# A block inverse by halves: 64-row, 64-column products in the eight DeltaNet heads

## The chip, the cores and the metric

The kernel runs on one core of a Trainium2 chip. The metric is the device time of one execution in microseconds (us), the median of several runs. The matrix engine is called PE here (its weight loads PEld), the vector engine DVE, the scalar engine ACT, GpSimd POOL, and the engine that issues loads SP.

## The reference, cut to what matters

The kernel is one transformer layer over 256 tokens with 1024 channels: an attention branch, a gated delta rule branch and a memory branch, mixed by gates, and after them a layer that gathers 128 expert rows for each token. The change touches the delta rule alone. For each of 8 heads and each chunk of the sequence it solves a unit lower triangular system:

```python
lower = jnp.where(strict, jnp.einsum('bhncd,bhnmd->bhncm', k_beta, k) * decay, 0.0)
a_mat = lower + jnp.eye(C, dtype=f32)
sol = lax.linalg.triangular_solve(a_mat, rhs, left_side=True, lower=True, unit_diagonal=True)
```

The reference works in chunks of 64 tokens. The kernel takes chunks of 128 (so two, NC = 2, for the 256 tokens) and builds the inverse of the 128 x 128 triangular matrix itself.

## The kernel before

The inverse is built by doubling. `BT[:, s, :]` holds, transposed, the part of the lower triangle that level s joins: inside each diagonal block of size 2^(s+1), the lower left quarter. `X` is the inverse of the diagonal blocks found so far, and `XT` its transpose. A level computes Y = B X and then X = X - X Y. With LEVELS = 7, level 0 needs no product, and levels 1 to 6 have two products each: the Y product (L1784) into PSUM bank 4, which DVE copies to `Y` (L1190), and the Z product (L1804) into bank 3, which DVE subtracts from `X` (L1208). Both chunks lie side by side, so tiles are 128 x 256 and each product is two matmuls of 128 x 128 by 128 x 128. Up to level 5 (WIDE), DVE turns `X` into `XT` (L1188); at level 6 PE turns it (L1780) and DVE copies it (L1185). Level 6 computes the transposed result alone: Z has `Y` as weights (L1806) and DVE subtracts it from `XT` (L1210). Until level 5 is done, `X` is zero outside the two 64 x 64 diagonal blocks of each chunk; only level 6 fills the lower left 64 x 64 block.

The values here are plain f32. A plain f32 matmul stands in the trace as two records, each with a weight load of its own; a matmul of the one-pass kind (fp32r) stands as one.

PE runs its stream in the order in which it is written. Between the steps of the inverse `fill(n)` puts n steps of the input projections of the next head, each of three one-pass matmuls of 128 weight columns by 256 columns (L1618 to L1620, called fill below). FILLS = (8, 3, 2, 3, 2): 2 steps stand between Y and Z, and 3 between Z and the next level's Y. The rest of the 64 steps of a head's eight weight tiles follows at the end of the head. Level 2 has the transposes of the attention probabilities behind its Y product (L1788 to L1790), level 4 the attention output (L1794, L1795).

Around the inverse DVE has the causal convolution of the next head (L1126), placed between the copy of `Y` and the subtraction at levels 2 to 5. ACT splits weight tiles into a high part (L582), POOL makes the low part (L962) and the masks `BT` (L977).

Seven heads run in a loop, the eighth behind it. Four memory heads, the branch products, the output projection and the gather of the experts follow.

Of the kernel before, what the change touches and what calls it, by code (L numbers as in the profile page):

```python
# [11 lines left out]
ALU = mybir.AluOpType  # L12
# [3 lines left out]
P = 128  # L16
T = 256
# [5 lines left out]
MEM_HEADS = 4  # L23
EPS = 1e-6
LEVELS = 7


WIDE = 5
# [86 lines left out]
def hybrid_layer(nc, cst_d, where, x_d, mem_d, rows, w_in, in_tiles, a_log, dt_bias, ffn_g, w_kv, kv_tiles, branch_tiles, w_out,  # L115
                 w_q, keys1, keys2, peer_uv, out_d):
    with ExitStack() as ctx:
# [44 lines left out]
        ps = ctx.enter_context(nc.psum_tensor("ps", [P, 8, 512], F32))  # L162
# [12 lines left out]
        def carve(n):  # L175
            a = taken[0]
            taken[0] += n
            assert taken[0] <= ARENA, taken[0]
            return words(a, n)
# [58 lines left out]
        HT = 2 * T  # L238
# [9 lines left out]
        BT = carve(LEVELS * T).rearrange("p (s n) -> p s n", s=LEVELS)  # L248
# [13 lines left out]
        AT = carve(384)  # L262
        X = carve(T)
        XT = carve(T)
        Y = carve(T)
        dv = carve(T)
        vp = carve(T)
        vn = carve(T)
# [770 lines left out]
        def _(dve):  # L1039
            def done(name):  # L1040
                return names[name].sem
# [56 lines left out]
            for table in (cos, sin):  # L1098
                for i, gain in enumerate((R_MQ, R_MK)):
                    part = table[:, i * T:(i + 1) * T]  # L1100
# [52 lines left out]
            def head(h, last=False):  # L1153
                b0, b1 = (small[:, bass.ds(h + (136 + 8 * c), 1)] for c in range(NC))

                on(dve, "decay_masked", h)
                on(dve, "kq_dots0", h)
                dve.scalar_tensor_tensor(out=LT[:, 0:T], in0=ps[:, 4, 0:T], scalar=b0, in1=Dm[:, 0:T], op0=ALU.mult, op1=ALU.mult)
                on(dve, "kq_dots1", h)
                dve.scalar_tensor_tensor(out=LT[:, T:384], in0=ps[:, 5, 0:P], scalar=b1, in1=Dm[:, T:384],  # L1160
                                         op0=ALU.mult, op1=ALU.mult).then_inc(done("LT_ready"), 1)

                on(dve, "scores", h)
                dve.tensor_tensor(sm, ps[:, 6, 0:384], mask, ALU.add).then_inc(done("masked"), 1)
                on(dve, "masked", h)
                dve.tensor_reduce(mx[:, 0:1], sm[:, 0:P], AX.X, ALU.max)
                dve.tensor_reduce(mx[:, 1:2], sm[:, P:384], AX.X, ALU.max).then_inc(done("maxes"), 1)

                dve.scalar_tensor_tensor(out=AT[:, 0:T], in0=ps[:, 4, T:HT], scalar=float(HD) ** -0.5, in1=Dm[:, 0:T],
                                         op0=ALU.mult, op1=ALU.mult)  # L1170
                dve.scalar_tensor_tensor(out=AT[:, T:384], in0=ps[:, 5, P:T], scalar=float(HD) ** -0.5, in1=Dm[:, T:384],
                                         op0=ALU.mult, op1=ALU.mult).then_inc(done("AT_ready"), 1)
                on(dve, "maxes", h)
                dve.tensor_scalar(mx[:, 2:4], mx[:, 0:2], -float(HD) ** -0.5, None, ALU.mult).then_inc(done("negmax"), 1)

                two = lambda a: a.rearrange("p (c j) -> p c j", c=NC)
                idb = ident[:, None, :].to_broadcast([P, NC, P])
                on(dve, "B_made", h * LEVELS)
                dve.tensor_tensor(two(XT), idb, two(BT[:, 0, :]), ALU.subtract)
                on(dve, "lvlZ", h * LEVELS)  # L1180
                dve.tensor_tensor(two(X), idb, two(ps[:, 3, 0:T]), ALU.subtract).then_inc(done("lvlX"), 1)
                for s in range(1, LEVELS):
                    if s > WIDE:
                        on(dve, "lvlT", h * (LEVELS - 1 - WIDE) + (s - 1 - WIDE))
                        dve.tensor_copy(XT, ps[:, 3, T:HT])  # L1185
                    elif s > 1:
                        on(dve, "lvlX", h * LEVELS + (s - 1))
                        dve.transpose(XT, X).then_inc(done("XT_turned"), 1)  # L1188
                    on(dve, "lvlY", h * (LEVELS - 1) + (s - 1))
                    dve.tensor_copy(Y, ps[:, 4, 0:T]).then_inc(done("lvlYc"), 1)  # L1190
                    if s == 1:

                        on(dve, "probs", h)
                        dve.reciprocal(mx[:, 6:8], mx[:, 4:6]).then_inc(done("psums"), 1)
                    if s == 2 and not last:
                        convolve(h + 1, "conv0", 1)
                    if s == 3 and not last:
                        convolve(h + 1, "conv0", 2)
                    if s == 4 and not last:
                        convolve(h + 1, "conv0", 3)  # L1200
                        convolve(h + 1, "conv0v", 1)
                    if s == 5 and not last:
                        convolve(h + 1, "conv0v", 2)
                        convolve(h + 1, "conv0v", 3)
                        convolved(h + 1)
                    on(dve, "lvlZ", h * LEVELS + s)
                    if s < LEVELS - 1:
                        ins = dve.tensor_tensor(X, X, ps[:, 3, 0:T], ALU.subtract)  # L1208
                    else:
                        ins = dve.tensor_tensor(XT, XT, ps[:, 3, T:HT], ALU.subtract)  # L1210
                    ins.then_inc(done("lvlX"), 1)

                if not last:
                    dn_parts(h + 1)
                on(dve, "sol0", h)
                dve.tensor_copy(vp[:, 0:P], ps[:, 4, 0:P]).then_inc(done("vp0"), 1)
                dve.tensor_scalar(vn[:, 0:P], ps[:, 4, 0:P], b0, None, ALU.mult)
                on(dve, "cross", h)
                dve.tensor_tensor(w1, dv[:, P:T], ps[:, 3, 0:P], ALU.subtract).then_inc(done("w1_ready"), 1)
                if not last:  # L1220
                    att_parts(h + 1)
                on(dve, "sol1", h)
                dve.tensor_scalar(vn[:, P:T], ps[:, 4, 0:P], b1, None, ALU.mult).then_inc(done("vn_ready"), 1)
                if not last:
                    rotate(h + 1)
                    normed(h + 1)
# [34 lines left out]
            two = lambda a: a.rearrange("p (i t) -> p i t", i=2)  # L1261
# [308 lines left out]
        def _(pe):  # L1570
            def done(name):
                return names[name].sem
# [176 lines left out]
            def head(h, last=False):  # L1749
# [25 lines left out]
                for s in range(1, LEVELS):  # L1775
                    on(pe, "B_made", h * LEVELS + s)
                    on(pe, "lvlX", h * LEVELS + (s - 1))
                    if s > WIDE:
                        for c in range(NC):
                            ins = pe.transpose(ps[:, 3, T + c * P:T + (c + 1) * P], X[:, c * P:(c + 1) * P], ident)  # L1780
                        ins.then_inc(done("lvlT"), 1)
                    for c in range(NC):
                        a, b = c * P, (c + 1) * P
                        ins = pe.matmul(ps[:, 4, a:b], BT[:, s, a:b], X[:, a:b], start=True, stop=True)  # L1784
                    ins.then_inc(done("lvlY"), 1)
                    if s == 2:
                        on(pe, "pnorm", h)
                        pe.transpose(ps[:, 5, 0:P], pr[:, 0:P], ident)  # L1788
                        pe.transpose(ps[:, 5, P:T], pr[:, P:T], ident)
                        pe.transpose(ps[:, 5, T:384], pr[:, T:384], ident).then_inc(done("p_turned"), 1)  # L1790
                    if s == 4:
                        on(pe, "pT_ready", h)
                        on(pe, "vtok_kept", h)
                        pe.matmul(ps[:, 6, 0:T], vtok[:, 0:P], pT[:, 0:T], start=True, stop=False, skip_group_check=True)  # L1794
                        pe.matmul(ps[:, 6, P:T], vtok[:, P:T], pT[:, T:384], start=False, stop=True,  # L1795
                                  skip_group_check=True).then_inc(done("att_out"), 1)
                    fill(FILLS[2])
                    on(pe, "lvlYc", h * (LEVELS - 1) + (s - 1))
                    if 1 < s <= WIDE:
                        on(pe, "XT_turned", h * (WIDE - 1) + (s - 2))  # L1800
                    for c in range(NC):
                        a, b = c * P, (c + 1) * P
                        if s < LEVELS - 1:
                            ins = pe.matmul(ps[:, 3, a:b], XT[:, a:b], Y[:, a:b], start=True, stop=True)  # L1804
                        else:
                            ins = pe.matmul(ps[:, 3, T + a:T + b], Y[:, a:b], XT[:, a:b], start=True, stop=True)  # L1806
                    ins.then_inc(done("lvlZ"), 1)
                    fill(FILLS[3])

# [257 lines left out]
```

## Time and profile before

| what | us |
|---|---|
| median of 3 runs (lowest to highest) | 1212.28 (1211.66 to 1216.48) |
| the profiled execution's own time | 1212.86 |
| its span, first to last instruction | 1211.1 |
| the heads, roughly | 100 to 370 of the span |
| one head in the loop | 35.53 |

A row of the profile is a group of instructions (line, engine, operation, what is written and read, shapes, count) with its busy time and the mean of one, or, in a timeline, the start and the length of a run of like instructions. The length that the profile gives a matmul is modelled and longer than the pace at which matmuls follow one another, since they are pipelined; the pace is read from starts.

### The profile page before, as it was taken

The page shows a single profiled execution, that of the slowest core. Times are in us where ns is not written, and L with a number is a line of the kernel's source. Part 1 is how long each engine was busy: PE and PEld are TensorE (multiplying, and loading weights), DVE is VectorE, ACT ScalarE, POOL GpSimd, SP SyncE. Part 2 cuts the span into 40 slices and gives each one's busy share as a digit, 9 for nine tenths or more (in the row PEclk, how much of TensorE's full clock was granted, in tenths as well). Part 3 has the DMA queues.
Part 4 walks back from the last instruction along what each step waited for, and adds up shares of the span by engine and source line. Part 5 has one row for each costly group of instructions (what it writes and reads, how often), then busy time and mean ns, then how long its engine had stood idle before and what let it go on. Part 6 is the DMA issues. An engine that isn't in the chain of part 4 may idle for free.

```text
span 1211.1 us, 17118 instructions
## 1 busy us (share of the span) xinstructions
PE 1077.0 (89%) x5253; PEld 742.5 (61%) x5253; DVE 722.8 (60%) x1726; ACT 528.0 (44%) x1045; POOL 618.8 (51%) x448
## 2 busy tenths in 40 slices
PE   8998999999999999999978879779788797887776
PEld 5878999999998999975524335234243252342232
DVE  5626666666653222236867666766676667666656
ACT  4555666666667776513332333233323332332221
POOL 3377776667774665832443444434344344344342
PEclk9999999999999999999999999999999999999999
DMA  7343333333332444966999999999999999999997
GB/s 260 115 153 125 121 110 121 116 119 123 118 129 100 140 139 139 340 266 271 397 423 420 421 421 421 421 421 420 422 422 422 421 422 421 422 421 422 421 421 320
DMA packets 61157, 355.22 MB, mean 293 GB/s; under 512 B 7999, under 2 KB 8510, under 8 KB 27198
## 3 DMA queue, kind: packets, MB, share of 16 engines
q0 software_dynamic: 36864, 268.45, 53.4%
q1 hardware_dynamic: 24254, 86.27, 20.5%
q8 instruction: 21, 0.34, 0.1%
q14 instruction: 18, 0.15, 0.0%
HBM read 353.65 MB, written 1.05 MB: 293 GB/s over the span
## 4 chain that ended last, share of the span: by engine, by line
PE 54%; DMA 29%; issue 6%; ACT 5%; POOL 2%; DVE 2%; DVEq 0%; POOLq 0%; ACTq 0%; SPq 0%
DMA top<-peer_uv_dram,route 16%; PE ps L1973 12%; DMA front<-peer_uv_dram,route 11%; PE ps L1618 8%; PE ps L1619 8%; PE ps L1620 8%; PE ps L1939 4%; PE ps L1924 2%; PE ps L1784 2%; POOL split L962 2%; PE ps L1804 2%; DMA front<-branch_tiles_dram 1%; ACT top L899 1%; ACT split L582 1%; PE ps L1885 1%
## 5 line engine op out<-in xcount | busy, mean ns | idle before, releaser
L1973 PE MATMUL ps<-top 128*128 128x512 f32 x632 | 294.3, 604 | 86.8 <-ACT top L899 86.8
L962 POOL TENSOR_TENSOR split<-front,split 128x1024 fp32r<-128x1024 f32 x123 | 297.4, 2432 | 144.4 <-ACT split L582 144.2
L1012 POOL DMA_INDIRECT top<-peer_uv_dram,route x160 | 175.1, 1094 | 239.3 <-PE ps L1973 231.2
L1973 PEld LDWEIGHTS ps<-top 128*128 128x128 f32 x632 | 114.0, 189 | 254.6 <-ACT top L899 147.7
L1398 DVE CUSTOM_DVE_ANT_0 top<-top,scratch 128x1024 f32<-128x1024 f32 x160 | 195.9, 1225 | 118.4 <-DMA top<-peer_uv_dram,route 118.3
L1618 PE MATMUL ps<-split 128*128 128x256 f32 (+1 forms) x768 | 241.5, 314 | 6.2 <-POOL split L962 2.9
L1619 PE MATMUL ps<-split 128*128 128x256 f32 (+1 forms) x768 | 224.6, 292 | 0.0
L1620 PE MATMUL ps<-split 128*128 128x256 f32 (+1 forms) x768 | 224.6, 292 | 0.0
L899 ACT ACTIVATE top<-cst,route 128x128 f32<-128x128 f32 x254 | 88.1, 394 | 258.5 <-DVE route L1406 257.0
L582 ACT ACTIVATE split<-front 128x1024 fp32r<-128x1024 f32 x128 | 133.5, 1057 | 114.9 <-PE ps L1620 85.3
L1618 PEld LDWEIGHTS ps<-split 128*128 128x128 f32 x768 | 147.1, 191 | 13.7 <-issue 5.3
L1619 PEld LDWEIGHTS ps<-split 128*128 128x128 f32 x768 | 147.1, 192 | 3.7 <-issue 1.0
L1620 PEld LDWEIGHTS ps<-split 128*128 128x128 f32 x768 | 146.6, 191 | 2.8
L1973 PE MATMUL ps<-front,top 128*128 128x512 f32 x256 | 124.0, 607 | 24.5 <-ACT top L899 24.4
L1012 POOL DMA_INDIRECT front<-peer_uv_dram,route x64 | 65.8, 1028 | 130.1 <-PE ps L1973 95.3
L1398 DVE CUSTOM_DVE_ANT_0 front<-front,scratch 128x1024 f32<-128x1024 f32 x64 | 78.3, 1224 | 39.7 <-DMA front<-peer_uv_dram,route 39.6
L1973 PEld LDWEIGHTS ps<-front,top 128*128 128x128 f32 x256 | 46.8, 190 | 87.0 <-issue 46.4
L895 ACT ACTIVATE route<-route 128x2 f32<-128x2 f32 x127 | 25.9, 204 | 167.8 <-DVE route L1398 167.5
L1939 PEld LDWEIGHTS ps<-scratch,branch_part 128*128 128x128 f32 x288 | 50.3, 190 | 19.3 <-issue 14.3
L1939 PE MATMUL ps<-scratch,branch_part 128*128 128x256 f32 (+1 forms) x288 | 61.1, 357 | 0.3 <-DVE scratch L1485 0.3
L1973 PE MATMUL ps<-scratch,top 128*128 128x512 f32 x128 | 60.7, 597 | 0.0
L1398 DVE CUSTOM_DVE_ANT_0 scratch<-scratch 128x1024 f32<-128x1024 f32 x32 | 39.2, 1225 | 30.2 <-DMA scratch<-peer_uv_dram,route 30.2
(298 smaller groups left out, 1575.8 us busy)
## 6 DMA issues: line engine op xcount, KB each, us to landing
front<-in_tiles_dram SPq DMA_DIRECT2D x80, 512.0 KB, 3.3
front<-branch_tiles_dram SPq DMA_DIRECT2D x24, 512.0 KB, 3.4
front<-in_w_in_dram SPq DMA_DIRECT2D x8, 512.0 KB, 4.5
front<-in_w_mem_kv_dram SPq DMA_DIRECT2D x8, 512.0 KB, 3.6
front<-kv_tiles_dram SPq DMA_DIRECT2D x8, 512.0 KB, 4.2
top<-in_w_out_dram SPq DMA_DIRECT2D x8, 512.0 KB, 5.5
rest<-peer_w_q_by_head_dram SPq DMA_DIRECT2D x3, 1024.0 KB, 8.9
gate_part<-peer_w_q_by_head_dram SPq DMA_DIRECT2D x3, 1024.0 KB, 14.7
```

Of the source, the lines that this page charges most:

```text
L582: act.activation(halves[slot(kind, i)][:, 0], raw[slot(kind, i)], ACT.Copy).then_inc(hi_ready, 1)
L895: act.activation(gelu[c][:, a:b], acts[c][:, a:b], ACT.Gelu_apprx_tanh).then_inc(names["gelu"].sem, 1)
L899: act.activation(diag[:, k % 8, :], ident, ACT.Copy, scale=coef[c][:, k:k + 1]).then_inc(names["diag"].sem, 1)
L962: pool.tensor_tensor(halves[slot(kind, i)][:, 1], raw[slot(kind, i)], halves[slot(kind, i)][:, 0], ALU.subtract).then_inc(lo_ready, 1)
L1012: pool.indirect_dma_start(rows_uv[k % RING], None, peer_uv, bass.IndirectOffsetOnAxis(ap=idx[c][:, k:k + 1], axis=0)).then_inc(s_row[k % R ...
L1398: dve.tensor_tensor_reduce(out=row, in0=row, in1=h2[:, c, :], scale=1.0, scalar=0.0, op0=ALU.mult, op1=ALU.add, accum_out=acts[c][:, k:k + ...
L1618: pe.matmul(dst, lhs[0], rhs[0], start=first, stop=False)
L1619: pe.matmul(dst, lhs[0], rhs[1], start=False, stop=False)
L1620: return pe.matmul(dst, lhs[1], rhs[0], start=False, stop=last)
L1784: ins = pe.matmul(ps[:, 4, a:b], BT[:, s, a:b], X[:, a:b], start=True, stop=True)
L1939: ins = pe.matmul(ps[:, 6 + i, a:b], wq[par][:, k, i * P:(i + 1) * P], h2T[:, k, a:b], start=(k == 0), stop=(k == KT - 1))
L1973: ins = pe.matmul(ps[:, 2 * c + half, :], diag[:, k % 8, :], rows_uv[k % RING][:, D + half * 512:D + (half + 1) * 512], start=False, stop= ...
```

## The change

Levels 1 to 5: each chunk's Y and Z are made by two matmuls, one for each 64 x 64 diagonal block. The weights are 64 columns wide (all 128 rows), the moving operand is 64 columns, and the result goes to PSUM partitions 0 to 63 or 64 to 127, columns of the chunk packed to 64. `Y` becomes 128 x 128 for both chunks, and its copy with it. The subtraction becomes two instructions of 64 partitions with 2 x 64 elements each. Level 6: only the lower half of Y is computed (one matmul for each chunk), and Z is one matmul for each chunk, of 64 weight columns by 64 columns, into partitions 0 to 63; the subtraction is one instruction of 64 partitions. The waits, the fill and everything else stay.

```diff
-        Y = carve(T)
+        Y = carve(P)
...
-                    dve.tensor_copy(Y, ps[:, 4, 0:T]).then_inc(done("lvlYc"), 1)
+                    dve.tensor_copy(Y, ps[:, 4, 0:P]).then_inc(done("lvlYc"), 1)
...
-                        ins = dve.tensor_tensor(X, X, ps[:, 3, 0:T], ALU.subtract)
+                        for part in range(2):
+                            a, b = part * HALF, (part + 1) * HALF
+                            ins = dve.tensor_tensor(two(X)[a:b, :, a:b], two(X)[a:b, :, a:b], two(ps[a:b, 3, 0:P]), ALU.subtract)
                     else:
-                        ins = dve.tensor_tensor(XT, XT, ps[:, 3, T:HT], ALU.subtract)
+                        ins = dve.tensor_tensor(two(XT)[0:HALF, :, HALF:P], two(XT)[0:HALF, :, HALF:P], two(ps[0:HALF, 3, T:T + P]),
+                                                ALU.subtract)
...
                     for c in range(NC):
-                        a, b = c * P, (c + 1) * P
-                        ins = pe.matmul(ps[:, 4, a:b], BT[:, s, a:b], X[:, a:b], start=True, stop=True)
+                        for part in range(2) if s < LEVELS - 1 else (1,):
+                            rows_, of = part * HALF, c * P + (part * HALF if s < LEVELS - 1 else 0)
+                            ins = pe.matmul(ps[rows_:rows_ + HALF, 4, c * HALF:(c + 1) * HALF],
+                                            BT[:, s, c * P + rows_:c * P + rows_ + HALF], X[:, of:of + HALF], start=True, stop=True)
...
                     for c in range(NC):
-                        a, b = c * P, (c + 1) * P
+                        a, b = c * HALF, (c + 1) * HALF
                         if s < LEVELS - 1:
-                            ins = pe.matmul(ps[:, 3, a:b], XT[:, a:b], Y[:, a:b], start=True, stop=True)
+                            for part in range(2):
+                                rows_ = part * HALF
+                                ins = pe.matmul(ps[rows_:rows_ + HALF, 3, a:b], XT[:, c * P + rows_:c * P + rows_ + HALF], Y[:, a:b],
+                                                start=True, stop=True)
                         else:
-                            ins = pe.matmul(ps[:, 3, T + a:T + b], Y[:, a:b], XT[:, a:b], start=True, stop=True)
+                            ins = pe.matmul(ps[0:HALF, 3, T + a:T + b], Y[:, a:b], XT[:, c * P + HALF:(c + 1) * P], start=True, stop=True)
```

## Rows read from the trace of the kernel before

**Rows 1.** The page: busy time of each engine, and PE's in 40 slices

```profile
PE 1077.0 (89%) x5253; PEld 742.5 (61%) x5253; DVE 722.8 (60%) x1726; ACT 528.0 (44%) x1045; POOL 618.8 (51%) x448
...
PE   8998999999999999999978879779788797887776
```

**Rows 2.** Busy time by stretch, one head of the loop

```profile
core 0: us, PE busy (x) PEld busy (x) DVE busy (x) ACT busy (x) POOL busy (x), PEclk, DMA share, GB/s
136.05:171.58 35.53, 35.53 (x283) 34.29 (x282) 22.85 (x51) 23.33 (x40) 25.19 (x17) 1.00 0.34 117
```

**Rows 3.** The chain that ended last, pieces of one head: start, us, what

```profile
142.33 0.45 PE ps L1784 x4
143.49 0.59 PE ps L1804 x4
...
146.96 0.45 PE ps L1804 x4
...
152.76 0.52 PE ps L1806 x4
...
165.78 0.86 PE ps L1755 x2
```

**Rows 4.** Groups of PE by line and shape, whole span

```profile
L1784 PE MATMUL ps<-rest,scratch 128*128 128x128 f32 x192 | 29.4, 275 | 1.4 <-DVE rest L1181 1.4
L1804 PE MATMUL ps<-rest 128*128 128x128 f32 x160 | 26.4, 288 | 0.0
L1806 PE MATMUL ps<-rest 128*128 128x128 f32 x32 | 5.5, 293 | 0.0
```

**Rows 5.** Timeline of PE, the narrowest moving operand and what follows it

```profile
22.47 3.64 PE L1611 MATMUL ps<-wba,scratch 128*128 128x16 f32 x32
25.95 0.42 PE L1838 MATMUL ps<-cst,scratch 128*128 128x128 f32 x2
```

**Rows 6.** Timeline of one head, all engines: levels 3, 4 and 6

```profile
142.81 0.42 DVE L1190 COPY rest<-ps 128x256 f32<-128x256 f32 x1 [0.62 <-PE ps L1784]
...
143.21 0.28 PE L1620 MATMUL ps<-split 128*128 128x256 f32 x1
...
143.36 0.52 PEld L1804 LDWEIGHTS ps<-rest 128*128 128x128 f32 x4
...
143.83 0.36 PE L1618 MATMUL ps<-split 128*128 128x256 f32 x1
...
144.11 0.42 DVE L1208 TENSOR_TENSOR rest<-rest,ps 128x256 f32<-128x256 f32 x1
...
144.87 0.54 PEld L1784 LDWEIGHTS ps<-rest,scratch 128*128 128x128 f32 x4
...
146.68 0.28 PE L1620 MATMUL ps<-split 128*128 128x256 f32 x1
...
146.80 0.61 PE L1804 MATMUL ps<-rest 128*128 128x128 f32 x4
147.16 0.36 PE L1618 MATMUL ps<-split 128*128 128x256 f32 x1
...
147.37 0.28 PE L1619 MATMUL ps<-split 128*128 128x256 f32 x1
...
147.60 0.28 PE L1618 MATMUL ps<-split 128*128 128x256 f32 x1
...
152.48 0.28 PE L1620 MATMUL ps<-split 128*128 128x256 f32 x1
...
153.04 0.36 PE L1618 MATMUL ps<-split 128*128 128x256 f32 x1
```

**Rows 7.** Groups of DVE by line and shape, 100 to 372 us

```profile
L1190 DVE COPY rest<-ps 128x256 f32<-128x256 f32 x48 | 20.4, 425 | 27.0 <-PE ps L1784 26.8
...
L1219 DVE TENSOR_TENSOR rest<-rest,ps 128x128 f32<-128x128 f32 x8 | 2.3, 288 | 2.7 <-PE ps L1814 2.7
...
L1216 DVE COPY rest<-ps 128x128 f32<-128x128 f32 x8 | 2.3, 284 | 0.9 <-PE ps L1811 0.9
```

More of the change, by code:

```diff
@@ L25 @@
 LEVELS = 7
+HALF = P // 2
 WIDE = 5
```

## The prediction

> **What bounds the kernel now.** I read the page first, then the heads by stretch, then the chain, then the timeline of one head. The page shows PE as the busiest engine over the first third, where the change lies [rows 1]. By stretch it is plainer: a head in the loop lasts 35.53 us and PE is busy for 35.53 us of it, at full clock, while DVE, ACT and POOL have 22.9, 23.3 and 25.2 us and the transfers take a third of the queues' time [rows 2]. So a head lasts as long as PE's stream is, and nothing else in it matters unless PE waits for it. PE does wait, in slivers that a modelled matmul length covers up: the chain has the four records of a Y product in 0.45 us and those of a Z product in 0.45 us where PE comes late, but in 0.59 us at levels 3 and 5 and 0.52 us at levels 1 and 6, where it stands before the copy of Y (one of each is shown) [rows 3]. The reader is to see two things: microseconds are won or lost only through the pace of PE's records and these slivers, and what one head gains or loses comes eight times and reaches the end undiminished, since the stages behind the heads start from their results.
>
> **What is removed and added on PE.** Each f32 matmul is two records. Before, a head has 24 matmuls of the inverse, 48 records (24 at L1784, 20 at L1804, 4 at L1806; the counts 192, 160 and 32 of [rows 4] over 8 heads). After, levels 1 to 5 have 8 matmuls each and level 6 has 4: 44 matmuls, 88 records. The columns that stream are the same in levels 1 to 5 (twice the matmuls, half as wide) and half in level 6. So all hangs on what a record of 64 by 64 costs, and no record in this trace has fewer than 127 weight columns. From rows at full width: four records of 128 moving columns take 0.45 us, 0.1125 each, and two of 512 columns 0.86 us, 0.43 each [rows 3]. The straight line through them is 0.83 ns for a column and 7 ns fixed, which makes 60 ns for 64 columns. Before, 48 x 0.1125 = 5.40 us a head; after, 88 x 0.060 = 5.28 us. That is -0.12 us a head, -1.0 us in all.
>
> The bound above: 32 records of only 16 moving columns still took 25.95 - 22.47 = 3.48 us, 0.109 each [rows 5]. The stream is not what holds them, so it is either the load of 128 weight columns or something owed to each record whatever its width. If it is the first, it halves with 64 weight columns and the 60 ns stand. If the second, 88 records cost 9.59 us, +4.19 a head, +33.5 us in all. The bound below: the two halves use different columns of the array and could run side by side. Then the 80 records of levels 1 to 5 cost 30 ns each and the 8 of level 6 cost 60, together 2.88 us: -2.52 a head, -20.2 us in all. I take 60 ns, because load and stream both halve.
>
> **The borders between full and half width.** This is the term I hold to decide the sign. Each product of the inverse stands between fill at full width, so a head has 12 groups of half-width records, 24 borders, 192 in the kernel. Today a group's first weight load is issued under the matmul in front, and a border costs nothing: round a four-record product that need not wait for a copy, the last fill record in front starts at 146.68 and the second behind it at 147.37, 0.69 us apart, and that is 4 x 0.1125 and two fill records of 0.12 (two of those lie between 147.37 and 147.60) [rows 6]. Whether loads still slip under matmuls when the columns are grouped differently no row shows. From below, a border costs 0. If the load behind a border is not hidden, it costs a full load of about 0.109 [rows 5] on the way out, and half of that, 0.055, on the way in: 0.08 on the mean, 192 x 0.08 = 15.7 us. From above, the new group waits until the old matmul has left the array: a matmul is in flight for 0.275 us [rows 4] but keeps the pace for only 0.1125, so 0.163 more, 0.245 in all, 192 x 0.245 = 47 us. I take 0.08, since of the three it is nearest to a row, that of the load (half in, whole out), and since I think some loss likelier than none; both ends stay in the range.
>
> On this the Trainium skill, "TensorEngine Tiling (Array Packing)", section Tiling Modes, Key Properties, says that changing the tiling mode, and not merely the tile, drains the TensorE. By that rule a border costs the upper end just worked out, and the kernel would go to 1255 us; by the row with no lost time at a border between the two f32 kinds, all of full width, it would cost nothing and give 1208. This trace has no border between modes and decides neither.
>
> **What goes away on DVE.** The copy of Y has 256 columns and takes 0.425 us; a 128-column copy from PSUM takes 0.284 [rows 7], 0.14 shorter. At level 3 the copy begins at 142.81 and ends at 143.23, and PE issues the load of Z at 143.36. From the last fill record in front to the first behind is 143.21 to 143.83, 0.62 us, against 0.48 at level 4 (146.68 to 147.16), where PE has the attention output in between: 0.14 lost [rows 6]. Level 5 has the same loss, level 6 0.56 against 0.48 (152.48 to 153.04), so 0.08, and level 1 as much as level 6 [rows 3, 6]. Together 0.44 a head; the shorter copy covers all of it. That gives -3.5 us over eight heads; it would be nothing if something else is late at the same places. Levels 2 and 4 have no such loss to give.
>
> **What is added on DVE.** The subtraction becomes two instructions of 128 elements. The nearest row is 0.288 for one [rows 7], so 0.58 against 0.42, +0.16. At level 3 it starts at 144.11 and ends at 144.53; PE needs its result for the load at 144.87 [rows 6]. With 0.13 for the signal (the copy above: 143.23 to 143.36) the slack is 0.21, and 0.16 fits into it: cost 0. It is near the edge: at an end 0.05 later in each of levels 1 to 4 it would be 1.6 us. At level 5 the convolution goes ahead of it; it starts 0.14 earlier with the shorter copy and ends as before. Without this cover (no fill behind Z) the 0.16 would be paid 40 times, 6.4 us. At level 6 the subtraction shrinks to one of 0.29.
>
> **The sum.** -1.0 - 3.5 + 15.7 = +11.2 us against the profiled execution's own time of 1212.86, which is 0.58 above the median of the runs. On the median's scale, 1212.3 + 11.2 = 1223.5 us.
>
> **The rivals.**
> 1. Slower by borders of about 0.03 to 0.16 us each, halves in turn: the forecast, 1213 to 1239. Chance 0.38.
> 2. Borders cost nothing, halves in turn: 1212.3 - 4.5 = 1207.8, with the edge of the subtraction and a few ns a record 1204 to 1212. For it: the f32 and the one-pass kind alternate today without loss. This ends on the other side of the forecast; it decides as soon as a border costs less than 4.5 / 192 = 0.023 us. Chance 0.24.
> 3. The two halves of a pair run side by side: 1212.3 - 20.2 - 3.5 = 1188.6 without a border cost, 1204 with 0.08 for each. Against it: each record brings its own weight load, and the loads of one instruction stand between the streams of the two. Range 1186 to 1206. Chance 0.18. The same page of the Trainium skill, "TensorEngine Tiling (Array Packing)", section Performance Considerations, offers two-fold column tiling for a left free dimension of 64 or less; it does not bear on the numbers above.
> 4. Each record costs 0.109 whatever its width: 1212.3 + 33.5 - 3.5 = 1242. For it: the 16-column rows. Chance 0.08.
> 5. Each border waits for the array to empty: 1212.3 - 4.5 + 47 = 1255. Chance 0.12. This is the page's rule on modes taken in full.
> That the halves don't come out as half-width records at all is possible; then 88 records of 0.109 is rival 4.
>
> **How the numbers follow.** The likeliest case gives 1223.5. Its own range is 1213 to 1239. The range of all reaches down into rival 3 and up past rival 4, leaving out its lower half and most of rival 5: 1198 to 1246. A measurement of this kernel tells about 0.5%, 6 us, from no change: 1206.2 to 1218.3. Faster: nearly all of rival 3 and a little of rival 2, 0.22. Same: most of rival 2 and the low end of the forecast, 0.28. Slower: the rest of the forecast and rivals 4 and 5, 0.50.
>
> **What would show it.** In the changed kernel's timeline: the pace of half-width records (60 ns is my step, 109 is rival 4, starts of a pair within a few ns are rival 3); at level 4, where no copy is waited for, the time from the last fill record in front of Z to the second behind it, 0.69 us now (8 x 0.06 + 0.24 and two borders: 0.88 for the forecast, 0.72 for rival 2, 1.2 for rival 5, 0.5 for rival 3); the load of Z at level 3 no longer behind the copy; a loop head of 36.9 us instead of 35.53. The prediction is wrong if the borders cost less than 0.023 or more than 0.2 us, or if the halves overlap.

## The result and the profile after

The changed kernel takes 1220.79 us (median of 6 runs, 1219.16 to 1222.72) against 1214.60 for the kernel before (6 runs on the same chips). The ratio of the runs is 1.0067, 95% interval 1.0054 to 1.0080: slower by about 8 us (the two medians by themselves are 6.2 us apart). The forecast was 1223.5 us, +11.2. The sign, the place and the size of the sum came out near; two of its three terms did not, as shown below. They missed in opposite directions.

The busy time by stretch, one head of the loop, answers to [rows 2]:

```profile
core 0: us, PE busy (x) PEld busy (x) DVE busy (x) ACT busy (x) POOL busy (x), PEclk, DMA share, GB/s
136.11:172.59 36.48, 36.48 (x322) 33.06 (x322) 22.91 (x55) 23.34 (x40) 25.19 (x17) 1.00 0.34 114
```

A head went from 35.53 to 36.48 us, and PE is still busy for all of it at full clock. 0.95 x 8 = 7.6 us, and the span grew by 7.8 (1211.1 to 1218.9): the heads hold the whole loss. The groups of the page say little more, since the modelled length of a matmul hides the pace; they show the shape and the count, and the shorter copy (to [rows 4] and [rows 7]):

```profile
L1789 PE MATMUL ps<-rest,scratch 128*64 128x64 f32 x352 | 21.6, 234 | 0.0
L1812 PE MATMUL ps<-rest 128*64 128x64 f32 x320 | 18.1, 234 | 0.0
L1191 DVE COPY rest<-ps 128x128 f32<-128x128 f32 x48 | 14.0, 292 | 25.5 <-PE ps L1789 25.5
L1815 PE MATMUL ps<-rest 128*64 128x64 f32 x32 | 3.6, 234 | 0.0
```

L1789 is now the Y product, L1812 Z of levels 1 to 5, L1815 Z of level 6, L1622 to L1624 the fill; 128*64 is the part of the array that is used. The counts are the 88 records a head of the prediction.

The timeline of level 4, the place that the prediction had named (to [rows 6]; start, length, what):

```profile
146.94 0.28 PE L1624 MATMUL ps<-split 128*128 128x256 f32 x1
...
147.15 0.31 PEld L1812 LDWEIGHTS ps<-rest 128*64 128x64 f32 x8
147.15 0.45 PE L1812 MATMUL ps<-rest 128*64 128x64 f32 x8
147.53 0.19 PEld L1622 LDWEIGHTS ps<-split 128*128 128x128 f32 x1
...
147.76 0.28 PE L1623 MATMUL ps<-split 128*128 128x256 f32 x1
```

From the last fill record in front (146.94) to the second behind it (147.76) are 0.82 us. Before it was 0.69; the forecast said 0.88, rival 2 0.72, rival 3 0.5. But look at the first load: it is issued at 147.15, 0.21 us after the fill matmul, and its eight loads lie within 0.31 us. Both are new. The same stretch at level 6, where the product has four records, all for the same half of the columns:

```profile
153.03 0.28 PE L1624 MATMUL ps<-split 128*128 128x256 f32 x1
153.24 0.31 PEld L1815 LDWEIGHTS ps<-rest 128*64 128x64 f32 x4
...
153.84 0.28 PE L1623 MATMUL ps<-split 128*128 128x256 f32 x1
```

Four records in one half take as long as eight in two halves: 0.81 us. So a record takes 58 ns of its half (experiments below give the slope), and the halves run side by side. Eight records then cost 0.234 us, and 0.82 - 0.24 (two fill records) - 0.234 leaves 0.34 us for two borders, 0.17 each.

The waits for the copy are gone. Level 3, to [rows 6]:

```profile
142.77 0.29 DVE L1191 COPY rest<-ps 128x128 f32<-128x128 f32 x1 [0.58 <-PE ps L1789]
...
143.34 0.28 PE L1624 MATMUL ps<-split 128*128 128x256 f32 x1
143.56 0.31 PEld L1812 LDWEIGHTS ps<-rest 128*64 128x64 f32 x8
```

The copy ends at 143.06. The load follows the fill matmul by 0.21 us (0.20 to 0.21 at the other borders into half width, level 4 among them), so nothing waits for the copy any more.

### The profile page after: what moved, and what is told of

Same layout as the page of the kernel before. It is cut to its first block, busy times and chain, and to the rows that moved or that the text cites. A ratio compares the mean times of both kernels' runs of the same rounds, so it can differ in the third digit from the quotient of the medians.

```text
span 1218.9 us, 17798 instructions
## 1 busy us (share of the span) xinstructions
PE 1086.2 (89%) x5573; PEld 733.2 (60%) x5573; DVE 717.5 (59%) x1766; ACT 528.1 (43%) x1045; POOL 622.8 (51%) x448
## 4 chain that ended last, share of the span: by engine, by line
PE 57%; DMA 28%; issue 6%; ACT 5%; DVE 2%; POOL 1%; DVEq 0%; POOLq 0%; ACTq 0%; SPq 0%
DMA top<-peer_uv_dram,route 16%; PE ps L1982 12%; DMA front<-peer_uv_dram,route 11%; PE ps L1622 11%; PE ps L1623 9%; PE ps L1624 9%; PE ps L1948 4%; PE ps L1789 1%; ACT top L900 1%; PE ps L1812 1%; PE ps L1933 1%; PE ps L1894 1%; DMA scratch<-peer_uv_dram,route 1%; ACT L896 1%; ACT L890 1%
## 5 line engine op out<-in xcount | busy, mean ns | idle before, releaser
L1622 PE MATMUL ps<-split 128*128 128x256 f32 (+1 forms) x768 | 243.2, 317 | 6.2 <-POOL split L963 3.0
L1624 PE MATMUL ps<-split 128*128 128x256 f32 (+1 forms) x768 | 224.7, 293 | 0.0
L1622 PEld LDWEIGHTS ps<-split 128*128 128x128 f32 x768 | 147.0, 191 | 19.2 <-issue 5.3
L1624 PEld LDWEIGHTS ps<-split 128*128 128x128 f32 x768 | 146.6, 191 | 2.8
```

The source lines that it names most:

```text
L1622: pe.matmul(dst, lhs[0], rhs[0], start=first, stop=False)
L1624: return pe.matmul(dst, lhs[1], rhs[0], start=False, stop=last)
```

## The experiments

Each was timed against the kernel before. "The changed kernel" is that of the change; a head is measured by the start of the same matmul in two heads running.

**1. The order of the halves.**

```diff
-                    for c in range(NC):
-                        for part in range(2) if s < LEVELS - 1 else (1,):
+                    for part in range(2) if s < LEVELS - 1 else (1,):
+                        for c in range(NC):
```

> The changed kernel with the matmuls of each product in another order: both chunks' upper halves first, then both lower halves (A0 A1 B0 B1 instead of A0 B0 A1 B1). Nothing else differs, and the result is the same. Theory one: the halves of a neighbouring pair run side by side because they use different columns of the array, two records in 58 ns. Then only A1 and B0 can overlap, a product takes three matmul times of 0.117 us instead of two, +0.117 x 10 products x 8 heads = +9.4 us over the changed kernel, near 1230 us, ratio to the kernel before 1.014 to 1.015. Rival: a half-width record costs 29 ns whatever stands beside it. Then the time stays that of the changed kernel, ratio 1.0067.

Measured: 1221.42 us, ratio 1.0070 (1.0053 to 1.0087); a head 36.55 us against 36.48. The order costs 7 ns a product, not 117. My reason for expecting more, that PE's stream must be in order A B A B for halves to overlap, is wrong. It does not follow that they don't overlap: the run left that open, as each half may be issued ahead on its own. Experiment 4 was made to decide it.

**2. Z at full width.** Packed `Y` allows Z in one matmul for each chunk with all 128 weight columns: no border, and the same result.

```diff
                         if s < LEVELS - 1:
-                            for part in range(2):
-                                rows_ = part * HALF
-                                ins = pe.matmul(ps[rows_:rows_ + HALF, 3, a:b], XT[:, c * P + rows_:c * P + rows_ + HALF], Y[:, a:b],
-                                                start=True, stop=True)
+                            ins = pe.matmul(ps[:, 3, a:b], XT[:, c * P:(c + 1) * P], Y[:, a:b], start=True, stop=True)
```

> The changed kernel with Z of levels 1 to 5 made by one full-width matmul for each chunk: weights XT of 128 columns, moving Y of 64 columns, the same packed result. Borders between full and half width fall from 24 to 14 a head. Theory one (a border costs 0.17 us): a Z product goes from 0.234 + 0.342 = 0.576 us to 4 records of 0.109 = 0.436 us, -0.14 x 5 x 8 = -5.6 us against the changed kernel, ratio to the kernel before about 1.002. Rival, the 0.08 us a border of the prediction with overlapping halves: a Z product goes from 0.39 to 0.44 us, +1.6 us, ratio 1.008. The pace of the records with 128 weight columns and 64 moving ones should be 0.109 us.

Measured: 1215.74 us, ratio 1.0027 (1.0012 to 1.0042), a head 35.89 us: -0.59 against the changed kernel where -0.70 was expected, and the rival's +0.2 a head is out. The timeline of this kernel at a Z product (L1810):

```profile
142.32 0.28 PE L1624 MATMUL ps<-split 128*128 128x256 f32 x1
142.44 0.55 PE L1810 MATMUL ps<-rest 128*128 128x64 f32 x4
...
143.00 0.28 PE L1623 MATMUL ps<-split 128*128 128x256 f32 x1
```

0.68 us from fill to fill, as with 128 moving columns before (0.69), and Z starts 0.12 us behind the fill matmul instead of 0.21. With 128 weight columns the pace stays at 0.112 us although half as many columns stream.

**3. More borders, and its control.** One fill step moved between the two chunks of Y; in the changed kernel and, as the control, in the kernel before.

```diff
+                        if c == 0 and s < LEVELS - 1:
+                            fill(1)
```

> The changed kernel with one step of the fill moved from the tail of the head to between the two chunks of the Y product, levels 1 to 5. The same instructions run, with 10 borders more in each head. Theory one, 0.17 us a border: +0.17 x 80 = +13.6 us over the changed kernel, near 1234 us, ratio to the kernel before 1.018. Rival, 0.08 us a border: +6.4 us, ratio 1.012. Rival, a loss that belongs to each product or matmul and not to the border: no change, 1.0067.

> Control for the last run: the kernel before, all at full width, with the same step of the fill moved from the tail of the head to between the two chunks of the Y product, levels 1 to 5. Both theories expect no change within 0.3%; if moving the step by itself costs or gains something, the last run is to be read against that.

Measured: 1253.39 us, ratio 1.0312 (1.0289 to 1.0336), and for the control 1235.83, ratio 1.0184 (1.0167 to 1.0201). The control missed both theories: moving five fill steps forward costs 3.1 us a head by itself. Its waits of PE, 100 to 372 us (engine and line, waited for, us in total, times, longest):

```profile
PE ps L1816 <- DVE rest L1216: 9.8, 7, 1.4
PE ps L1618 <- POOL split L962: 5.0, 7, 0.8
```

The steps were taken from the tail of the head. Each consumes an eighth of a weight tile sooner than POOL has split it, and the copy of the solution (L1216 on DVE) comes late. What makes it late stands in front of it in the control:

```profile
195.34 2.39 POOL L962 TENSOR_TENSOR split<-front,split 128x1024 fp32r<-128x1024 f32 x1 [2.79 <-ACT split L582]
195.97 2.04 DVE L1231 CAST squares<-scratch 128x512 fp32r<-128x512 f32 x1
...
198.65 0.28 DVE L1216 COPY rest<-ps 128x128 f32<-128x128 f32 x1
```

The same cast (L1231) takes 0.42 us in every loop head of the kernel before, where POOL's split of a tile starts behind it. Here it starts while POOL is at work, takes 2.04 us, and ends 0.3 us after POOL's instruction. With such side effects in both runs, the pair is read locally. In the kernel with more borders a Y product is now two groups of four records, two in each half:

```profile
141.23 0.28 PE L1624 MATMUL ps<-split 128*128 128x256 f32 x1
141.44 0.34 PE L1789 MATMUL ps<-rest,scratch 128*64 128x64 f32 x4
...
141.93 0.28 PE L1623 MATMUL ps<-split 128*128 128x256 f32 x1
142.04 0.28 PE L1624 MATMUL ps<-split 128*128 128x256 f32 x1
142.25 0.34 PE L1789 MATMUL ps<-rest,scratch 128*64 128x64 f32 x4
...
142.74 0.28 PE L1623 MATMUL ps<-split 128*128 128x256 f32 x1
```

141.23 to 141.93 and 142.04 to 142.74 are 0.70 us each, against 0.82 for eight records. Four records less are 0.12 us less, 58 ns a pair; the remaining 0.70 - 0.24 - 0.117 = 0.34 is there twice. The price belongs to the group, not to its matmuls: 0.17 us a border. In the whole, the ten borders and the change itself add 1.86 us a head to the control, where 1.7 + 0.95 = 2.65 was due; by its busy time PE stands idle 0.5 us less in it (1.7 against 2.2 us a head), so part of the price fell into waits that were there already. The starts show which two: at the copy of the solution the control has 2.11 us from fill to fill and the kernel with more borders 1.73, and at the second Y group of level 3 the control waits 0.38 us for a weight tile (0.84 us instead of 0.47) and the other does not. Together that is the missing 0.8. The whole taken by itself would fit 0.08 us a border as well (0.8 + 0.95 = 1.75), so the price of 0.17 rests on the starts.

**4. Both halves in the same columns.** The only change is where the lower half of Z is written, and from where its subtraction reads.

```diff
-                                ins = pe.matmul(ps[rows_:rows_ + HALF, 3, a:b], XT[:, ...
+                                ins = pe.matmul(ps[0:HALF, 3, part * P + a:part * P + b], XT[:, ...
```

> The changed kernel with both halves of Z (levels 1 to 5) written to PSUM partitions 0 to 63, in columns side by side, so that both use the same 64 columns of the array; the second subtraction reads them from there. Same result, same instructions, same widths, same borders. Theory: halves run side by side only in different columns of the array. Then the eight records of Z take 58 ns each in turn, 0.47 us instead of 0.234, +0.234 x 5 x 8 = +9.4 us over the changed kernel, ratio to the kernel before 1.014 to 1.015. Rival: a half-width record costs 29 ns by itself. Then nothing changes, 1.0067. The order of the halves moved nothing in the run before, so both were left open by it.

Measured: 1228.79 us, ratio 1.0143 (1.0128 to 1.0158), a head 37.61 us: +1.13 against the changed kernel, where 5 x 0.234 = 1.17 was expected. The rival falls. The timeline at level 1 of this kernel (L1813 is Z):

```profile
138.16 0.28 PE L1625 MATMUL ps<-split 128*128 128x256 f32 x1
138.38 0.68 PE L1813 MATMUL ps<-rest 128*64 128x64 f32 x8
138.99 0.39 PE L1623 MATMUL ps<-split 128*128 128x256 f32 x1
```

From Z's first record to the fill behind are 0.61 us, against 0.38 (147.15 to 147.53) with the halves in different columns. The columns of the array and the PSUM partitions written change together here, so the run does not tell which of the two makes the halves wait for each other.

**5. More cover for the copy.** The waits for the copy, tested in the kernel before by one constant.

```diff
-        FILLS = (8, 3, 2, 3, 2)
+        FILLS = (8, 3, 3, 3, 2)
```

> The kernel before with one constant changed: three steps of the fill between Y and Z instead of two (FILLS 8, 3, 3, 3, 2), the rest of the tail shorter by six steps. It tests the gain of the shorter copy by itself: PE waited for the copy of Y 0.44 us a head at levels 1, 3, 5 and 6. If these waits were real losses, the kernel gains 0.44 x 8 = 3.5 us, ratio 0.997. Rival: the waits move elsewhere (a weight tile not split in time, a chain that gets too long), ratio 1.000 or above.

Measured: 1232.74 us, ratio 1.0175 (1.0158 to 1.0192). The rival holds, far beyond its words. The waits at the products are gone, but PE waits for weight tiles (8.7 us in 13 waits) and for the copy of the solution:

```profile
PE ps L1618 <- POOL split L962: 8.7, 13, 1.1
PE ps L1814 <- DVE rest L1216: 6.7, 7, 1.0
```

The copy of the solution is late for the same reason as in experiment 3: the cast in front of it takes 1.61 us beside POOL's split. In the whole the run is inconclusive as a test of the term, since it moves the fill; by the starts the waits were real, since every Z product now has 0.69 us from fill to fill, where levels 3 and 5 had 0.825 before. Six steps of fill sooner cost 2.7 us a head, more than the change itself; only the five steps of experiment 3's control cost more, 3.1.

**6. Packed at full width.** `X` of levels 1 to 5 holds each row's own diagonal block in 64 columns for each chunk, so both products are one full-width matmul for each chunk with 64 moving columns, and the copy and the subtraction have 128 elements.

```diff
+                            ins = pe.matmul(ps[:, 4, c * HALF:(c + 1) * HALF], BT[:, s, a:b], Xp[:, c * HALF:(c + 1) * HALF], start=True, stop=True)
...
+                            ins = pe.matmul(ps[:, 3, c * HALF:(c + 1) * HALF], XT[:, a:b], Y[:, c * HALF:(c + 1) * HALF], start=True, stop=True)
...
+                    if s < WIDE:
+                        ins = dve.tensor_tensor(Xp, Xp, ps[:, 3, 0:P], ALU.subtract)
```

> A packed form at full width: for levels 1 to 5 X is kept as 128 rows by 64 columns for each chunk (each row holds its own diagonal block), both products are one matmul for each chunk with 128 weight columns and 64 moving columns, the copy of Y and the subtraction are one instruction of 128 elements each. No border between widths arises. Level 6 is that of the kernel before. Expected by theory one (record 0.109 instead of 0.1125, waits for the copy gone at levels 1, 3 and 5, 0.08 left at level 6): -0.14 - 0.35 = -0.49 us a head, -3.9 us, ratio to the kernel before 0.997. If the pace of a record with 128 weight columns fell with the moving columns, to 0.06, it would be -2.1 us a head more, ratio 0.983. Rival: the transposes, now two instructions of half the partitions, come late for Z and give the gain back, ratio 1.000 or above.

Measured: 1212.88 us, ratio 1.0003 (0.9989 to 1.0017), a head 35.57 us. The waits for the copy at levels 1, 3 and 5 are gone, but a new one stands before the transposes of level 6:

```profile
149.20 0.59 DVE L1222 TENSOR_TENSOR rest<-rest,ps 64x128 f32<-64x128 f32 x2 [0.23 <-DVE rest L1128]
...
149.51 0.28 PE L1635 MATMUL ps<-split 128*128 128x256 f32 x1
149.90 0.20 PEld L1795 LDWEIGHTS ps<-cst,rest 128*128 128x128 f32 x2 [0.32 <-issue]
```

The last subtraction, in two halves so that `X` is unpacked, begins late behind the convolution and ends at 149.79; PE's load follows at 149.90, 0.39 behind the fill matmul. What I had named, late transposes of `XT`, was not it. A second new wait stands at level 1. The packed `X` of level 0 is made by two instructions (L1185) instead of one, and PE's first Y product waits for them:

```profile
170.06 0.58 DVE L1185 TENSOR_TENSOR rest<-cst,ps 64x128 f32<-64x128 f32 x2
...
170.55 0.28 PE L1635 MATMUL ps<-split 128*128 128x256 f32 x1
...
170.75 0.41 PEld L1800 LDWEIGHTS ps<-rest,scratch 128*128 128x128 f32 x3
```

The load follows the fill matmul by 0.20 us instead of a few ns; from fill to fill this product has 0.87 us instead of 0.70.

**7. Two mends of the packed kernel.** First the last convolution step behind that subtraction; then level 6 packed too.

```diff
-                        convolve(h + 1, "conv0v", 3)
-                        convolved(h + 1)
...
                     ins.then_inc(done("lvlX"), 1)
+                    if s == 5 and not last:
+                        convolve(h + 1, "conv0v", 3)
+                        convolved(h + 1)
```

> The packed kernel with the last convolution step of the next head moved behind the subtraction of level 5. In the packed kernel PE waited 0.30 us a head before the transposes of level 6, since the subtraction in two halves stood behind that step. Theory: the wait goes, -0.30 x 8 = -2.4 us, a head of 35.26 us, ratio to the kernel before 0.997 to 0.998. Rival: the step comes too late for ACT and the gain is given back there.

> The last kernel with level 6 packed too, still at full width: Y from 64 moving columns for each chunk, its copy 128 columns; Z one matmul for both chunks, with the two packed Y as 128 weight columns and the two XT halves as 128 moving columns (of its four 64 x 64 results two are used); the subtraction two instructions of 64 x 64. It removes one matmul (two records of 0.112, -0.22 us a head) and the wait for the last full copy (0.08): a head of 34.96 us, -0.57 us a head against the kernel before, -4.6 us in all, ratio 0.996. Rival: two subtractions that read from other partitions come late for the next product, ratio 0.998 or above.

Measured: 1212.59 us, ratio 1.0004 (0.9993 to 1.0014), a head 35.43; and 1212.78 us, ratio 1.0007 (0.9992 to 1.0022), a head 35.55 where 34.96 was expected. The first took away the wait at level 6, and 0.16 us of the 0.30 came back elsewhere (35.43 us against the 35.26 expected). The trace shows where: behind the inverse, PE's load for the next product of the solution (L1833) now waits for a copy on DVE.

```profile
187.07 0.30 PEld L1833 LDWEIGHTS ps<-rest 128*128 128x128 f32 x2 [0.18 <-DVE rest L1231]
```

Read from fill to fill, this kernel wins 0.48 us a head against the kernel before (0.35 at Z of levels 1, 3 and 5, 0.04 at level 2, 0.09 at level 6) and loses 0.17 at the first Y product and 0.21 at this copy; 0.10 is left, which is what the head shows. In the second kernel the same wait is longer, and takes all that packing level 6 gave:

```profile
188.29 0.63 ACT L612 ACTIVATE scratch<-rest 128x512 f32<-128x512 f32 x1
...
188.96 0.43 DVE L1247 CAST squares<-scratch 128x512 fp32r<-128x512 f32 x1 [0.38 <-ACT scratch L612]
...
190.14 0.29 DVE L1232 COPY rest<-ps 128x128 f32<-128x128 f32 x1
...
190.49 0.30 PEld L1835 LDWEIGHTS ps<-rest 128*128 128x128 f32 x2 [0.60 <-DVE rest L1232]
```

DVE stands before the squares that ACT makes for the next head (L612), and behind that split (L1247) stands the copy that PE needs (L1232). The sooner the inverse is done, the longer it waits here.

**8. That copy ahead of the split.**

```diff
-                if not last:
-                    dn_parts(h + 1)
                 on(dve, "sol0", h)
                 dve.tensor_copy(vp[:, 0:P], ps[:, 4, 0:P]).then_inc(done("vp0"), 1)
                 dve.tensor_scalar(vn[:, 0:P], ps[:, 4, 0:P], b0, None, ALU.mult)
+                if not last:
+                    dn_parts(h + 1)
```

> The last kernel with one more move: DVE makes the copy for the solution (vp, vn) ahead of the split of the next head's squares, not behind it. In the last kernel PE waited 0.55 us a head for that copy, because DVE stood in front of the squares that ACT had not made yet: what the packed inverse saved was waited away there. Theory: the wait goes, a head of 35.0 us against 35.53 of the kernel before, -0.5 x 8 = -4.3 us, ratio 0.996 to 0.997. Rival: the split of the squares is now late for its own sum on PE (the two dn sums), the wait moves there, a head of 35.4 us or more and a ratio of 0.999 or above.

Measured: 1227.47 us, ratio 1.0111 (1.0094 to 1.0128), a head 37.26 at full clock. The rival, and more of it than I had priced:

```profile
PE ps L1752 <- DVE squares L1249: 14.7, 7, 2.1
```

PE's sum of the squares (L1752) waits 2.1 us in each of seven heads for a split that DVE now makes later. Coming later is only part of it:

```profile
193.25 2.55 POOL L964 TENSOR_TENSOR split<-front,split 128x1024 fp32r<-128x1024 f32 x1 [1.71 <-ACT split L584]
...
193.61 2.74 DVE L1249 TENSOR_TENSOR squares<-scratch,squares 128x512 fp32r<-128x512 f32 x1
```

DVE's step (L1249) takes 0.69 us in experiment 7's second kernel, where it starts before POOL's split. Here it starts 0.36 us behind POOL's start and takes 2.74: the 2.05 us more are the wait. At 0.69 us it would have ended at 194.30, just when PE runs out of other work (an estimate from these starts: PE's 2.1 us of idle time end at 196.41). No version here beats the kernel before; three packed ones equal it.

## Why the prediction came out as it did, step by step

**What bounds the kernel: right.** The loss is eight times that of one head, PE is the whole head, and nothing behind the heads gave it back or added much to it.

**The pace of half-width records: missed, and by much.** The step "I take 60 ns, because load and stream both halve" is right for one half of the columns: 58 ns. But the two halves run side by side, so a record of levels 1 to 5 costs 29 ns. The term is 10 products of 0.45 - 0.234 and two of level 6 with the same difference, -2.59 us a head, -20.7 us, where the sum had -1.0. Rival 3 named it with -20.2; what I held against it, that each instruction brings its own loads between its streams, does not hinder it. Experiment 4 shows it. The Trainium skill, "TensorEngine Tiling (Array Packing)", section Performance Considerations, offers two-fold column tiling for 64 columns or fewer, and here the trace agrees: 0.234 us for eight records in two halves, 0.23 more with both halves in the same columns.

**The borders: right in kind, half the size.** The sum had 0.08 us, for a load that is no longer hidden. Measured are 0.17, 24 x 8 x 0.171 = +32.8 us instead of +15.7. The trace shows in part what was left out. On the way in, the first load comes 0.21 us after the start of the last fill matmul, which keeps the pace for 0.12; so PE holds the load 0.09 us longer than that matmul streams, and only then loads. The load itself, an estimated 0.055 by the half of a full one, makes that 0.145, and 0.195 of the 0.34 are left for the way out, with its full load. By this estimate parts of both my bounds are paid: the unhidden load whole, and some 0.09 of the 0.163 us in flight. The rule that changing the tiling mode drains the TensorE (the Trainium skill, "TensorEngine Tiling (Array Packing)", section Tiling Modes, Key Properties) has the right direction; its full price by my upper bound was 0.245 a border, the trace has 0.17. The decision point of rival 2, 0.023 us, held only for halves in turn. With halves side by side a border may cost (20.7 + 4.2) / 192 = 0.13 us before the kernel gets slower, and it costs 0.17.

**The shorter copy: right, slightly larger.** The waits of 0.44 us a head went, and another 0.09 before the transposes of level 6, where the load had come late behind the convolution: -4.2 us instead of -3.5.

**The longer subtraction: right.** It takes 0.58 us and is covered everywhere.

**The sum.** -20.7 + 32.8 - 4.2 = +7.9 us, against a measured +7.6 in the heads. The forecast had -1.0 + 15.7 - 3.5 = +11.2. It landed near because 20 us of overlap that it held unlikely and 17 us of border that it left out cancel. That is luck: the forecast called itself wrong "if the halves overlap", and they do, so its mechanism was wrong. The combination stood in rival 3 alone, with 0.08 a border and 1204 us; with a border nearer its upper bound it was not worked out, and that is what happened (1188.6 + 32.8 = 1221 us). That is the flaw of the forecast: two unknowns that can hold together were priced mainly as rivals.

## What to carry to other kernels

On a busy PE, price narrow matmuls by groups: a group in half the columns pays about 0.34 us for entering and leaving, and earns the overlap only on its records, so groups of four or eight f32 records of 64 columns do not pay beside full-width work. Eight records in two halves save 0.216 us against the four full-width ones they replace, so a group would have to be about 13 records long to break even; that is an estimate, and no such group was run. Where two mechanisms are unknown and don't exclude each other, work out their combination too. And before tuning a step in such a head, look for the chain that ends just behind it, and for what the other engines will be doing then: here the squares for the next head took back nearly all that a faster inverse gave, and the dearest runs were those in which DVE's work on them fell beside POOL's split of a weight tile.

## What the runs showed of the hardware beyond that

- The halves overlap whatever their order in the stream: A B A B and A A B B differ by 7 ns a product.
- DVE's steps that make the squares (SBUF to SBUF, 128 x 512) are held when they start while POOL splits a weight tile: the cast takes 0.42 us alone and 2.0 (experiment 3) or 1.6 (experiment 5) beside it, the subtraction 0.69 alone and 2.7 (experiment 8), in each of the seven loop heads, and each ends 0.3 to 0.55 us after POOL's instruction. A step that had started before POOL's was not slowed, nor was the copy from PSUM at 190.14 in experiment 7's trace (0.29 us, with POOL at work).
- With 128 weight columns the pace of an f32 record is 0.109 to 0.113 us with 128, 64 or 16 moving columns alike ([rows 3], experiment 2, [rows 5]); halving the moving columns alone gives PE nothing.
- In the last run (experiment 8) the wait of PE was followed by a drop of its clock in two of the seven loop heads, which lasted 38.8 and 38.9 us instead of 37.3; of the 15 us that its span is longer than that of the kernel before, 3 are this. One of the two (busy time by stretch: the wait, what followed, and after):

```profile
193.40:196.40 3.00, 0.91 (x8) 0.70 (x7) 2.97 (x3) 2.03 (x3) 2.40 (x1) 1.00 0.28 108
196.40:200.40 4.00, 4.00 (x16) 3.62 (x17) 3.05 (x6) 0.69 (x1) 0.00 (x0) 0.57 0.76 258
200.40:204.40 4.00, 4.00 (x33) 3.87 (x32) 1.39 (x4) 3.31 (x5) 0.00 (x0) 1.00 0.01 4
```

PE had been idle for 2.1 us, and the granted clock of the next 4 us is 0.57 of full speed in the mean, so mostly 1.2 GHz instead of 2.4. The same wait in the next head (a stretch from 235.3 on) left it at 1.00.
